# Input projection of tile k+2 in the pooling mixer's slots, norms and row transposes among products, one convolution tap as a ScalarE copy added by GpSimd

## The diff under test

- The input projection of tile k+2 (before: k+1, in a stage of its own) is woven into the 32 slots of tile k's pooling mixer; tiles 0 and 1 have theirs ahead of the loop. There are three sets of residual and activation buffers instead of two.
- Rows of tile k+2 are transposed and normed among the up products of the first FFN. Rows of output of tile k-1 follow the output projection of tile k, and the norm of the first FFN stands between these and the up products.
- Tap 2 of the projection's convolution is a ScalarE copy with a scale into a buffer of its own, which GpSimd adds after VectorE's taps 1 and 0; the last tile keeps three taps on VectorE.
- Chunk steps of tile j are woven into the second FFN of tile j-2 and the first FFN of tile j-1 (tile 1: the first FFN of tile 0 alone; the last tile: also the mixer and the second FFN of tile 4). State steps of a chunk now follow its own first part, and one set of chunk buffers is used instead of two.
- The weight ring has seven slots instead of eight; the mixer's matrix has a buffer of its own.

The diff, cut to its core:

```diff
-R_PRE, R_P, R_UP, R_DN, R_ALONE = (0, 1, 4, 5, 6, 7), (0, 1, 2, 3, 4, 5, 6, 7), (0, 1, 2, 3), (0, 1, 2), (0, 1, 2, 4, 5, 6, 7)
-R_NMF, R_NML, R_A, R_B, R_SB = (3,), (2,), (4, 5), (6, 7), (4, 5, 6, 7)
+R_P, R_UP, R_DN, R_MIX, R_ALONE = (0, 4, 5, 6, 7), (0, 1, 2, 3), (0, 1, 2), (1, 2), (0, 1, 2, 4, 5, 6, 7)
+R_NM, R_A, R_B, R_SB, R_DECAY = (3,), (4, 5), (6, 7), (4, 5, 6, 7), (4, 5, 6, 7)
...
-NW = 8
+NW = 7
...
+LOAD_SLOTS = 31
+WIN_SLOT, MAP_SLOT = (13, 10, 5, 0), (17, 18, 15, 16, 12, 13, 7, 8)
...
     put(0, "P")
+    put(1, "P")
     for k in range(NTL):
-        put(k, "O")
-        if k + 1 < NTL:
-            put(k + 1, "P")
-        for s in ("U0", "D0", "M", "U1", "D1"):
+        for s in ("O", "U0", "D0"):
             put(k, s)
+        if k + 2 < NTL:
+            put(k + 2, "P")
+        put(k, "U1")
+        put(k, "D1")
     return out
...
+        late = [("B", j - 1, s) for s in B_OUT] if j else []
+        for i, s in enumerate(a_steps(lev(j))):
+            out.append(("A", j, s))
+            if i >= 1 and late:
+                out.append(late.pop(0))
             if s == "kk1" and j + 1 < n:
-                mine.append(("A", j + 1, "rows"))
+                out.append(("A", j + 1, "rows"))
             if s == "b20" and j + 1 < n:
-                mine.append(("A", j + 1, "prep"))
-        before = [("B", j - 1, s) for s in B_P] if j else []
-        lead, done = 6, 0
-        for i, s in enumerate(mine):
-            out.append(s)
-            while before and done < len(before) and i >= lead + done * max(1, (len(mine) - lead - 2) // len(before)):
-                out.append(before[done])
-                done += 1
-        out += before[done:]
-    return out + [("B", n - 1, s) for s in (B_S if jobs[-1][0] == "S" else B_P)]
+                out.append(("A", j + 1, "prep"))
+        if jobs[j][0] == "P":
+            out += [("B", j, s) for s in B_STATE]
+    return out + [("B", n - 1, s) for s in (B_S if jobs[-1][0] == "S" else B_OUT)]
...
+    W_PRE = 8 * 13 + 3 * 9
+    W_FFN = 44 * 13 + 16 * 18 + 2 * 25
+    W_MIX = 32 * 14
+    TOTAL = {"A": W_PRE + W_FFN, "B": W_MIX, "C": W_FFN}
+    def parts(self, j):
+        n = len(self.sched[j])
+        if j == 1:
+            return [(0, "A", n)]
+        stages = [(j - 2, "C"), (j - 1, "A")] + ([(j - 1, "B"), (j - 1, "C")] if TILES[j].last else [])
+        whole, out, done, seen = sum(self.TOTAL[s] for _, s in stages), [], 0, 0
+        for k, s in stages:
+            seen += self.TOTAL[s]
+            out.append((k, s, n * seen // whole - done))
+            done = n * seen // whole
+        return out
+    def woven(self, k, stage, main, side):
+        for j in range(1, NTL):
+            for pos, (kk, s, steps) in enumerate(self.parts(j)):
+                if (kk, s) == (k, stage):
+                    weave(main, side[j], self.TOTAL[stage], steps, 40 if pos == 0 else 0, 30)
+                    return
...
-            self.pe_out(pe, k, 0, 4)
-            if k:
-                self.pe_final(pe, k - 1)
-            if k + 1 < NTL:
-                self.pe_load(pe, k + 1)
-            for a in (4, 6):
-                self.pe_out(pe, k, a, a + 2)
-                if k + 1 < NTL:
-                    for dc in range(2 * a - 8, 2 * a - 4):
-                        self.pe_nm(pe, k + 1, "P", dc)
-            if k + 1 < NTL:
-                self.pe_proj(pe, k + 1)
-            else:
-                for dc in range(8):
-                    self.pe_nm(pe, k, "F0", dc)
-            self.woven(k, self.pe_main(pe, k), self.pe_chunk(pe, k + 1))
-        self.pe_final(pe, NTL - 1)
+            self.woven(k, "A", itertools.chain(self.pe_pre(pe, k), self.pe_up(pe, k, 0), self.pe_down(pe, k, 0)), side)
+            self.woven(k, "B", self.pe_proj(pe, k + 2, k), side)
+            self.woven(k, "C", itertools.chain(self.pe_up(pe, k, 1), self.pe_down(pe, k, 1)), side)
...
+    def pe_load(self, pe, k, s):
         S, stg, n = self.S, self.b["stg"], TILES[k].NT
...
+        if s < 8:
+            pe.wait_ge(S["ldx%d" % (k % 2)], k, len(list(self.row_blocks(TILES[k]))) - 1)
+            pb = self.ring.take(pe, R_UP, (k, "L", s), S[("evA", "evD")[s % 2]], k, "L", s)
             for b in range((n + 127) // 128):
                 m = min(128, n - b * 128)
...
+                i = pe.e.transpose(out=pb[:, b * 128:b * 128 + m], in_=stg[0:m, b, s * 128:(s + 1) * 128], identity=self.idf[0:m, 0:m])
+            i.then_inc(*S["tr"].mark(k, "L", s))
+        if s == 12:
+            for dc in range(8):
+                self.pe_nm(pe, k, "P", dc)
+        return 1
...
+    def dve_load(self, dve, k, s):
         S, n = self.S, TILES[k].NT
...
+        if s < 8 and s % 2:
+            dve.wait_ge(S["tr"], k, "L", s)
+            dve.e.tensor_copy(out=self.xT[k % 3][:, s, 0:n], in_=self.ring.of(k, "L", s)[:, 0:n]).then_inc(*S["evD"].mark(k, "L", s))
+        if s >= 14 and s % 2 == 0 and s < 30:
+            self.dve_norm(dve, k, "P", "nm0", (s - 14) // 2)
+        if s == 30 and not TILES[k].last:
+            self.dve_halo(dve, k, "P")
+        return 1
...
+        for idx in range(32):
+            if km is not None:
+                self.pool_mix(pool, km, idx)
+            if real:
+                if idx % 2 == 0:
+                    self.pool_ahead(pool, k, "P", idx // 2)
+                if not TILES[k].last and idx and PFC[idx - 1] < 24:
+                    fc = PFC[idx - 1]
+                    acc = b["t0"][fc % 6][:, 0:n]
+                    pool.wait_ge(S["cv"], k, "P", fc, "end")
+                    pool.e.tensor_tensor(out=acc, in0=acc, in1=b["spt"][fc % 3][:, 0:n], op=ALU.add).then_inc(*S["ad"].mark(k, fc))
+                u = 5 if idx == 25 else idx // 4 - 1 if idx % 4 == 3 else -1
+                if 0 <= u < 5 or idx == 25:
+                    for fc in range(3 * u, min(3 * u + 3, 16)):
+                        v = b["QKVZ"][:, fc, 0:n]
+                        pool.wait_ge(S["silu"], k, "P", fc)
+                        i = pool.e.tensor_tensor(out=b["sq16"][:, fc, 0:n], in0=v, in1=v, op=ALU.mult)
+                    i.then_inc(*S["sqh"].mark(k, u))
+            yield 14
...
+    def pe_proj(self, pe, k, km):
...
+            if km is not None:
+                self.pe_mix(pe, km, idx)
+            if real:
+                w = self.pe_piece(pe, k, "P", idx // 2).rearrange("p (c f) -> p c f", f=256)
+                c0 = idx % 2 * 128
+                if fc < 24:
+                    pb = self.ring.take(pe, R_P, (k, "P", fc), S["cv"], k, "P", fc, 0)
+                    out, o = pb[:, 0:n + 3], 0
+                else:
+                    pb = self.ring.take(pe, R_P, (k, "P", fc), S["z"], k, fc)
+                    out, o = pb[:, 0:n], 3
+                for kc in range(8):
+                    pe.wait_ge(S["xn"], k, "P", kc)
+                    i = pe.e.matmul(out, lhsT=w[:, kc, c0:c0 + 128], rhs=xn[:, kc, o:n + 3], start=(kc == 0), stop=(kc == 7))
+                i.then_inc(*S["up"].mark(k, "P", fc))
...
+    def act_proj(self, act, k, km):
...
+            if km is not None:
+                self.act_mix(act, km, idx)
+            if real:
+                pb = R.of(k, "P", fc)
+                act.wait_ge(S["up"], k, "P", fc)
+                if fc < 24:
+                    act.e.activation(out=b["t0"][fc % 6][:, 0:n], in_=pb[:, 3:3 + n], func=AF.Copy, scale=self.vcol("gcw", 72 + fc)).then_inc(*S["aff"].mark(k, "P", fc))
+                    if not st.last:
+                        if fc >= 3:
+                            act.wait_ge(S["ad"], k, fc - 3)
+                        act.e.activation(out=b["spt"][fc % 3][:, 0:n], in_=pb[:, 2:2 + n], func=AF.Copy, scale=self.vcol("gcw", 48 + fc)).then_inc(*S["t2"].mark(k, fc))
+                    if done <= fc - 2:
+                        tail(done)
+                        done += 1
...
+    def dve_proj(self, dve, k, km):
...
+            if km is not None:
+                self.dve_mix(dve, km, idx)
+            if real and fc < 24:
+                acc, pb = b["t0"][fc % 6], self.ring.of(k, "P", fc)
+                for tap in (2, 1, 0) if st.last else (1, 0):
+                    if tap == (2 if st.last else 1):
+                        dve.wait_ge(S["aff"], k, "P", fc)
+                        if not st.last:
+                            dve.wait_ge(S["t2"], k, fc)
+                    else:
+                        dve.wait_ge(S["cv"], k, "P", fc, tap + 1)
+                    self.dve_tap(dve, st, 3, tap, self.vcol("gcw", tap * 24 + fc), pb, acc).then_inc(*S["cv"].mark(k, "P", fc, tap))
...
+            if l == 0 and k + 2 < NTL and 1 <= s <= LOAD_SLOTS:
+                self.pe_load(pe, k + 2, s - 1)
+            if l == 1 and k + 2 < NTL and s == 1:
+                self.pe_decay(pe, k + 2, 3)
...
+        for gi in range(4):
+            if WIN_SLOT[gi] == m:
+                self.pool_windows(pool, k, gi)
...
+    def pe_mix(self, pe, k, m):
...
+        for dc in range(8):
```

(119 more changed lines are left out.)

948 lines of the change are left out of this document (419 added, 529 removed).

## The program it belongs to

```python
# trunk
for i in range(DEPTH):                       # 2
    h = rmsnorm(x, norm_mix[i])
    if i % N_MIXERS == 0:
        m, c, S = gdn_mixer(h, ...)
    else:
        m, pbuf = pool_mixer(h, ...)
    x = x + m
    h = rmsnorm(x, norm_ffn[i])
    f, fbuf = conv_ffn(h, ...)
    x = x + f
y = rmsnorm(x, norm_final)

# gdn_mixer: one projection, convolution of width 4 over q, k, v, then the chunked delta rule
proj = jnp.einsum('bld,de->ble', h, w_in)    # 1024 -> 4112
qkv_c, conv_new = causal_dwconv(conv_prev, qkv, conv_w)   # 3072 channels, 4 taps
qkv_c = jax.nn.silu(qkv_c)
o, S = gated_delta_rule(q, k, v, g, beta, S0, chunk)
out = (rmsnorm(o) * silu(z)) @ w_out

# pool_mixer: windows of 2, 4, 8, 16, four groups of 256 channels
pooled = wsum / cnt - hf[..., lo:hi]
outs.append(jnp.einsum('blc,ce->ble', pooled, w_grp[gi]))

# conv_ffn: 1024 -> 2 x 2816 -> 1024, convolution of width 3
u = jnp.einsum('bld,df->blf', h, w_up)
uc, buf = causal_dwconv(prev, u, conv_w)
return jnp.einsum('blf,fd->bld', jax.nn.silu(a) * b, w_down), buf
```

## Where the time went without the edit

| | before |
|---|---|
| median of 3 runs | 2620.95 us (2616.14 to 2621.75) |
| the profiled execution | 2616.46 us, span 2614.9 us |
| PE busy | 1973.7 us, 75% |
| VectorE busy | 1563.7 us, 60% |
| ScalarE busy | 1167.4 us, 45% |
| GpSimd busy | 948.9 us, 36% |
| mean granted TensorE clock, core 4 | 0.867 |
| cores | 2597.5 to 2614.9 us |

### One profiled run, no edit

The page is one execution under the profiler, slowest core; times in us unless marked ns, Lnnn a source line. Parts: engine busy times, 40 slices in busy tenths (PEclk is TensorE's granted clock), DMA queues, the critical chain, the costliest instruction groups (busy, mean ns, idle before and its releaser), DMA issues.

```text
span 2614.9 us, 46951 instructions; the slowest of 8 cores (2597.5 to 2614.9 us)
## 1 busy us (share of the span) xinstructions
PE 1973.7 (75%) x14876; PEld 1264.6 (48%) x14876; DVE 1563.7 (60%) x3062; ACT 1167.4 (45%) x2144; POOL 948.9 (36%) x1035
## 2 busy tenths in 40 slices
PE   6277656686788688879698888698879566889498
PEld 4245345474445355446355446365546333456265
DVE  5245553764764684765684765674856645465574
ACT  3244553462563462564463664363555243143152
POOL 4231244441254442244442243423234434422621
PEclk9567878797899799899799989799989787989599
DMA  8772779497588387478367444146344187945243
GB/s 152 141 129 84 143 149 189 91 181 192 127 197 174 80 179 220 129 193 200 80 171 212 135 155 155 59 135 188 106 139 147 57 167 152 302 144 168 62 125 114
DMA packets 190381, 387.05 MB, mean 148 GB/s; under 512 B 30794, under 2 KB 99546, under 8 KB 189657
## 3 DMA queue, kind: packets, MB, share of 16 engines
q1 hardware_dynamic: 147072, 288.00, 35.1%
q0 software_dynamic: 43072, 96.06, 24.7%
HBM read 421.64 MB, written 66.79 MB: 187 GB/s over the span
## 4 chain that ended last, share of the span: by engine, by line
PE 42%; DVE 16%; issue 13%; DMA 12%; POOL 8%; ACT 8%; SPq 1%; DVEq 0%; ACTq 0%; POOLq 0%
PE pb L1258 19%; PE pb L1359 9%; DVE arena L1003 7%; DMA w<-WS 3%; POOL arena L1436 3%; PE pb L1782 3%; DMA arena<-scr 3%; DVE U L834 2%; DMA WS<-wts 2%; PE pb L1267 2%; PE pb L1769 2%; ACT arena L1870 1%; PE pb L918 1%; POOL arena L2018 1%; DMA yp<-arena 1%
## 5 line engine op out<-in xcount | busy, mean ns | idle before, releaser
L1003 DVE SCALAR_TENSOR_TENSOR arena<-pb,vecs_sb,arena 128x384 f32<-128x384 f32 (+2 forms) x1488 | 800.5, 570 | 357.3 <-ACT arena L1285 290.2
L1258 PE MATMUL pb<-U,WS 128*128 128x386 bf16 (+1 forms) x4224 | 783.8, 332 | 89.1 <-DVE arena L1003 61.5
L1258 PEld LDWEIGHTS pb<-U,WS 128*128 128x128 bf16 x4224 | 404.5, 101 | 342.6 <-issue 144.2
L1285 ACT ACTIVATE arena<-pb,vecs_sb 128x384 f32<-128x384 f32 (+1 forms) x528 | 344.0, 655 | 379.5 <-PE pb L1258 283.0
L1340 POOL TENSOR_TENSOR arena<-arena 128x384 bf16<-128x384 f32 (+1 forms) x264 | 253.9, 962 | 529.4 <-ACT arena L1300 329.4
L1870 ACT ACTIVATE arena<-pb 128x512 bf16<-128x512 f32 (+1 forms) x461 | 259.4, 580 | 295.7 <-PE pb L1782 231.1
L1359 PE MATMUL pb<-arena,WS 128*128 128x384 bf16 (+1 forms) x2112 | 362.1, 323 | 15.4 <-DVE arena L1003 12.3
L918 PE MATMUL pb<-U,WS 128*128 128x387 bf16 (+3 forms) x1536 | 283.4, 340 | 33.3 <-DVE U L834 13.6
L1359 PEld LDWEIGHTS pb<-arena,WS 128*128 128x128 bf16 x2112 | 205.0, 99 | 130.4 <-issue 22.6
L1954 DVE TENSOR_TENSOR arena<-pb,msk 128x512 bf16<-128x512 f32 (+1 forms) x238 | 155.7, 667 | 157.5 <-PE pb L1769 156.9
L1782 PE MATMUL pb<-arena 128*128 128x128 bf16 (+1 forms) x1472 | 152.0, 236 | 129.3 <-ACT arena L1870 94.7
(11 more groups left out here) (199 smaller groups left out, 2402.8 us busy)
## 6 DMA issues: line engine op xcount, KB each, us to landing
WS<-w SPq DMA_DIRECT2D x274, 512.0 KB, 4.3
WS<-wts POOLq DMA_DIRECT2D x116, 512.0 KB, 8.7
WS<-w SPq DMA_DIRECT2D x130, 352.0 KB, 3.7
w<-WS SPq DMA_DIRECT2D x49, 512.0 KB, 7.4
WS<-wts POOLq DMA_DIRECT2D x62, 352.0 KB, 8.0
arena<-scr SPq DMA_DIRECT2D x34, 512.0 KB, 8.1
w<-WS SPq DMA_DIRECT2D x32, 352.0 KB, 7.0
w<-wts POOLq DMA_DIRECT2D x16, 512.0 KB, 12.1
```

Of the source, the lines that this page charges most:

```text
L1003: i = dve.e.scalar_tensor_tensor(out=out[:, off:off + m], in0=pb[:, off + tap:off + tap + m], scalar=w, in1=out[:, off:off + m], op0=ALU.m ...
L1258: ins = pe.e.matmul(pb[:, 0:n + 2], lhsT=w[:, ab, kc, :], rhs=xn[:, kc, 0:n + 2], start=(kc == 0), stop=(kc == 7))
L1285: act.e.activation(out=b["t0"][s % 6][:, 0:n], in_=self.ring.of(k, sg, "up", s)[:, 2:2 + n], func=AF.Identity, bias=self.vcol(fcb, fc), sc ...
```

## Expected

It took GpSimd, at 58 us, as fullest in the merged mixer and projection, and DMA as filling tile 0. Terms 129 + 15 + 10 + 10 - 10 - 25 gave 129 us less: 2492 us, range 2430 to 2590.

## Measured

The edit cost 3.2% of the run time.

The kernel became slower: 2705.67 us in the median (2701.3 us the fastest) against 2621.35 us, a ratio of 1.0323 with a 95% interval of 1.0298 to 1.0348. Medians are of all executions, of which some are slower on one half of the chip, while each ratio, by which the conclusions go, compares the others alone with executions of the kernel before taken beside them. The profiled execution has a span of 2704.5 us. The first part of its page shows that the work changed little: VectorE lost 42 us, GpSimd gained 126 us and ScalarE 64 us, as the moved tap asks for, and TensorE is busy 23 us longer, with the same number of instructions.

The account below looks back on a forecast made before the run.

Parts of the forecast that it names:

- mixer and projection of tiles 0 to 3: Projection woven into the mixer: 68 us instead of 111, 43 less in each of tiles 1 to 3, 15 in tile 0.
- the last tile's projection: Last tile's projection still has three taps on VectorE beside its edges: 10 us more.
- start: Before the tiles: rows and norm of tile 1 go among the first chunks, 10 us less.
- FFN stages, output rows and norms of tiles 0 to 3: Given back for packed chunk steps, one buffer set, seven weight slots and the exposed first FFN norm: 5 us a tile, 25.
- tile 4, its samples' chunk steps: The samples' chunk steps begin a stage earlier: 10 us less.
- the third: The 25 us given back, 5 a tile, for packed chunk steps, fewer buffers and weight slots, and the exposed norm.
- tile 0 for bound by DMA: Tile 0: DMA 84% busy over 320 us, with the projection's weight bytes on top, so only 15 us less.
- the step to 68 us: Merged mixer and projection: GpSimd fullest with 58 us of work, ScalarE waiting for its adds, so 68 us.
- The way to slower that was named: GpSimd windows delay adds, merged stretch 110 us; chunk steps with fewer slots 15 us in five tiles; about 2650; slower 0.10.

## Afterwards

### Why the prediction was wrong

The forecast was 2492 us, 129 us less; measured were 2705.67 us, 84 more, a ratio of 1.0323 (1.0298 to 1.0348). Set beside the profiles (90 us from span to span), the terms of the sum read:

| us, after less before | forecast | by the profiles |
|---|---|---|
| mixer and projection of tiles 0 to 3 | -144, and +10 for the last tile's projection | -74 |
| start | -10 | +17 |
| FFN stages, output rows and norms of tiles 0 to 3 | +25, for all tiles | +219 |
| tile 4, its samples' chunk steps | -10 | -66 |
| tile 5 | 0 | -6 |

The step that failed is the third. Chunk steps packed into fewer stages, the exposed norm and fewer buffers were given 5 us a tile, and the rows moved among the up products nothing. Main cause of the loss: that moved work lengthened the stages that took it in by 219 us, of which 123 lie in the first up stage, 63 in the second, 17 in the first down stage and 15 in the output projection, rows and norm. Two parts of it are shown by runs. Beside it the stretch of mixer and projection gained 74 us instead of 134.

**Main cause, first part: the row transposes share the PSUM ring of the up products.** PSUM is the memory in which TensorE leaves its results. In the first up stage of tiles 0 to 3, a group of row transposes for the tile after next stands between two up products, eight times, and both draw from the same four banks. In tile 2 these eight steps then take 35.4 us. With nothing changed but that the transposes use two banks of the chunk steps, they take 21.1 us, no product waits there for a tap of VectorE, and the kernel took 2670.41 us, a ratio of 1.0178 (1.0149 to 1.0207) instead of 1.0323, so about 36 us of the loss; the up stages of tiles 1 to 3 fell by 13 to 15 us each, the one of tile 0 by 2. The prediction had this work nowhere in its sum. The Trainium skill, "Perfetto Trace Analysis", section "Matmuls", says that independent groups should rotate through different PSUM banks so that reading one out overlaps the next group's matmuls. This case agrees and adds a size: with every second bank of the ring taken by transposes, the same eight steps took 35.4 us instead of 21.1.

**Main cause, second part: tile 1's chunk steps packed into one FFN.** They used to lie among all products of tile 0 and now lie in its first FFN alone. The kernel before with this alone took 2666.88 us, a ratio of 1.0118 (1.0026 to 1.0211), and its trace has tile 0 at 424 us instead of 386: 57 us more in the first FFN, 27 less in the mixer and the second up stage. In the kernel after, the first FFN of tile 0 takes 192 us, as with the packing alone, against 135 before, with DMA less busy than before. The prediction took tile 0 for bound by DMA, 84% busy, and counted it 15 us shorter; it is 76 us longer, with the projection of tile 2 counted in both times. With some 700 products of the chunk steps in the first FFN instead of 291 and DMA 60 and 68% busy in its two stages instead of 84 and 101%, the weight bytes are not what sets its length.

**The stretch of mixer and projection gained half of what was counted, and not by weaving.** The sum had the two together at 68 us instead of 111, 43 us less in each of tiles 1 to 3, and 15 less in tile 0. By the profiles they gained 28, 31, 13 and 3 us in tiles 0 to 3. GpSimd's work was right, 60.8 us in tile 2 for a forecast of 58; the step to 68 us, little more than the fullest engine's work, was not. The stretch took 96 us there, and its chain of waits passes through TensorE, VectorE, ScalarE and GpSimd in turn, with no line above 13% but the 23% in which an engine waited for nothing that the profile shows; TensorE is idle for 35 us of it, at a granted clock of 0.80. With the mixer's slots first and the projection behind them, not woven, the kernel had a ratio of 1.0320 (1.0286 to 1.0354), against 1.0323 woven. So weaving saved nothing that can be measured: over tiles 0 to 3 this stretch takes 414 us woven and 415 us apart, on the slowest cores. Part of what the stretch did gain is likely that hardly any chunk steps lie in it: the mixer alone fell from 46 to 38 us in tile 2. They are carried in the FFN stages instead, and the second up stage of tile 2 grew from 86.5 to 97.0 us. The Trainium skill, "Perfetto Trace Analysis", section "Optimization Strategy", says that where the most-contended engine changes between regimes, interleaving them may improve performance. Here it did not, 414 us against 415, though TensorE is busy 10 of 38 us in the mixer alone and 51 of 63 in the projection alone.

**The way to slower that was named was half of it.** It had GpSimd's windows delay the adds until the stretch took 110 us, and chunk steps and fewer weight slots cost 15 us a tile, 2650 us in all. The stretch took 101, 90 and 96 us in tiles 0 to 2, and putting the tap back on VectorE changed nothing that can be told (2702.61 us, a ratio of 1.0291). The slots are not shown to cost anything: with seven instead of eight the kernel before took 2626.86 us, a ratio of 1.0000 (0.9981 to 1.0018). That chunk steps cost time was right.

**The start** was forecast 10 us shorter and was 17 longer. The order of the chunk steps of after, put into the kernel before together with the single set of chunk buffers, makes the start 16 us longer (first output projection at 236.8 us instead of 220.6), with a ratio of 1.0026 (0.9986 to 1.0066) over the whole.

**The last but one tile** was forecast 10 us shorter and was 66 us shorter. The samples' chunk steps now begin a stage earlier; the stretch from its first up product to the next output projection falls from 371 to 313 us by the windows of before and after:

```profile
1902.00:2273.00 371.00, 265.24 (x1991) 161.49 (x1989) 204.24 (x341) 144.26 (x249) 160.14 (x132) 0.85 0.62 154
```
```profile
2056.00:2369.00 313.00, 243.02 (x1732) 142.24 (x1732) 191.87 (x320) 119.59 (x208) 139.90 (x122) 0.87 0.69 178
```

It looks like the same lever as in tile 0, pulled the other way: a chunk stream spread over more products costs less. That was not tried alone.

**What stays open.** The two parts shown are worth about 36 us (by the ratios) and 31 to 38 us (by the ratio and by the trace of tile 0) beside a loss of 84, the first measured in the kernel after and the second in the kernel before, so they need not add up exactly. The rest is a balance of terms that were not each isolated. With the transposes in other banks, the first up stages of tiles 1 to 3 are still 14 us longer each than before, with 248 products of the chunk steps in them instead of 168. The second up stages grew by 31, 21 and 10 us in tiles 0 to 2. The output projection, rows and exposed norm together grew by 16 us in tile 0 and by no more than 1 in tiles 1 to 3. In the second up stages the longest waits are for the broadcast of a chunk's decay rows (14.9 and 19.2 us in tile 0). But with the step that needs them moved away from their issue, the kernel took 2695.31 us, a ratio of 1.0289 (1.0249 to 1.0328), which is not told apart from 1.0323: these up stages fell by 10 to 18 us, stages behind them grew, and in tile 0 stores of weights took the broadcasts' place in the chain, with 14.4 and 21.3 us.

### What to carry to other kernels

Before moving work among the products of another stage, count the buffers that it draws on as well as the engine time: here one extra user of a ring of four banks cost 13 to 15 us in each of three stages of 116. Two stages whose engines wait for one another in a round need not shrink to the work of their fullest engine when they are woven; ask what a product waits for in each, and take the chain's time, not the busy time. And the cost of a serial side stream depends on the length over which it is spread: look at the stage with the most steps per product, not at the average over the kernel (57 us more in one FFN here, 27 given back elsewhere).

### What the runs showed of the hardware

Broadcasts of 512 KB took 10.1 us in the median from issue to landing over the kernel after, and 14.3 us in the second up stage of tile 0, where the queue by which GpSimd loads f32 weights had 60% of the DMA engines' time; on the chain one stood for 23.6 us. With the step that needs them moved away from their issue, their share of the chain fell from 5.9% of the span to 2.6%, about 89 us. The kernel took 10 us less, which the intervals do not tell from nothing, and in one stage the chain went through other transfers instead. So a share of the chain was far above the gain here. The granted clock went with TensorE's idle time: the mixer alone had 0.53 with TensorE busy 10 of 38 us, woven with the projection 0.80 with 61 of 96 us.
